# Ten 512-column zero products among the weight products, and an earlier eviction of the keys' latent

**Profile.** The page is one execution under the profiler, slowest core; times in us unless marked ns, Lnnn a source line. Parts: engine busy times, 40 slices in busy tenths (PEclk is TensorE's granted clock), DMA queues, the critical chain, the costliest instruction groups (busy, mean ns, idle before and its releaser), DMA issues.

```text
span 2110.0 us, 41240 instructions
## 1 busy us (share of the span) xinstructions
PE 2079.9 (99%) x17698; PEld 2050.1 (97%) x17698; DVE 1570.1 (74%) x2256; ACT 1030.5 (49%) x1339; POOL 15.4 (1%) x23
## 2 busy tenths in 40 slices
PE   8999999999999999999999999999999999999998
PEld 8999999999999999989999999999999999999998
DVE  7988798697686888887756786778866676666656
ACT  6444444444454566654567566544443344334443
POOL 1000000000000000000000000000000000000000
PEclk9999999999999999999999999999999999999999
DMA  7898888889674787677654755578866666666663
GB/s 269 297 340 289 296 304 299 272 293 327 219 247 130 261 288 264 204 254 283 199 155 121 199 157 165 186 237 310 305 188 183 192 184 190 185 185 190 186 185 120
DMA packets 248749, 483.01 MB, mean 229 GB/s; under 512 B 26347, under 2 KB 59735, under 8 KB 248311
## 3 DMA queue, kind: packets, MB, share of 16 engines
q1 hardware_dynamic: 247807, 480.16, 70.0%
q0 software_dynamic: 528, 0.15, 0.0%
q10 hardware_dynamic: 232, 0.06, 0.0%
HBM read 478.17 MB, written 8.44 MB: 231 GB/s over the span
## 4 chain that ended last, share of the span: by engine, by line
PE 96%; DVE 3%; DMA 1%; ACT 0%; issue 0%; SPq 0%; DVEq 0%; ACTq 0%
PE acc L1929 90%; PE side L1929 2%; PE sums L1929 2%; PE sums L2204 1%; DMA mod_raw<-in_w_mod 1%; DVE mod_raw L1193 0%; DVE w_lo L1205 0%; PE acc L2064 0%; DVE tmp L1260 0%; DVE h_lo L1275 0%; DMA x_tok<-in_x 0%; PE sums L2012 0%; ACT h_hi L721 0%; DVE m_prob L1600 0%; DVE h_lo L1625 0%
## 5 line engine op out<-in xcount | busy, mean ns | idle before, releaser
L1205 DVE TENSOR_TENSOR w_lo<-raw,w_hi 128x1024 fp32r<-128x1024 f32 x681 | 830.8, 1229 | 427.9 <-ACT w_hi L637 420.5
L637 ACT ACTIVATE w_hi<-raw 128x1024 fp32r<-128x1024 f32 x681 | 718.5, 1059 | 846.7 <-PE acc L1929 746.6
L1929 PE MATMUL acc<-h_hi,w_hi 128*128 128x256 f32 x3600 | 865.9, 282 | 9.9 <-DVE kq L1519 4.6
L1929 PE MATMUL acc<-h_lo,w_hi 128*128 128x256 f32 x3600 | 857.4, 280 | 0.0
L1929 PEld LDWEIGHTS acc<-h_hi,w_hi 128*128 128x128 f32 x3600 | 681.1, 190 | 20.9 <-issue 13.0
L1929 PEld LDWEIGHTS acc<-h_lo,w_hi 128*128 128x128 f32 x3600 | 680.4, 190 | 0.1
L1929 PE MATMUL acc<-h_hi,w_lo 128*128 128x256 f32 x3600 | 494.4, 280 | 0.0
L1929 PEld LDWEIGHTS acc<-h_hi,w_lo 128*128 128x128 f32 x3600 | 453.1, 190 | 0.0
L1193 DVE SCALAR_TENSOR_TENSOR mod_raw<-mod_raw,silu_row 128x1024 f32<-128x1024 f32 x192 | 234.2, 1220 | 17.4 <-DMA mod_raw<-in_w_mod 17.4
L1929 PE MATMUL acc<-f_hi,w_hi 128*128 128x256 f32 x704 | 169.8, 281 | 0.0
L1929 PE MATMUL acc<-f_lo,w_hi 128*128 128x256 f32 x704 | 169.7, 281 | 0.0
(11 more groups left out here) (338 smaller groups left out, 2111.7 us busy)
## 6 DMA issues: line engine op xcount, KB each, us to landing
mod_raw<-in_w_mod SPq DMA_DIRECT2D x192, 512.0 KB, 6.3
raw<-in_w_up SPq DMA_DIRECT2D x176, 512.0 KB, 3.8
raw<-in_a_w_in SPq DMA_DIRECT2D x128, 512.0 KB, 5.2
raw<-in_w_down SPq DMA_DIRECT2D x88, 512.0 KB, 4.3
raw<-in_a_w_out SPq DMA_DIRECT2D x64, 512.0 KB, 5.3
raw<-in_w_in SPq DMA_DIRECT2D x52, 512.0 KB, 3.7
raw<-in_b_w_in SPq DMA_DIRECT2D x40, 512.0 KB, 5.1
raw<-in_a_w_group SPq DMA_DIRECT2D x32, 512.0 KB, 5.3
```

What stands on the lines that cost most here:

```text
L637: last = act.activation(w_hi[s][:, :], raw[s][:, :], ACT.Copy)
L1205: last = dve.tensor_tensor(w_lo[s][:, :], raw[s][:, :], f32(w_hi[s][:, :]), ALU.subtract)
L1929: return pe.matmul(o, lhsT, rhs, start=start, stop=stop, skip_group_check=True)
```

**Old kernel.**

| what | value |
|---|---|
| time, median of 2 runs (lowest, highest) | 2121.35 us (2111.98, 2130.71) |
| profiled execution, its span | 2111.78 us, 2110.0 us |
| TensorE matmul, busy | 2079.9 us (99%) |
| TensorE weight load, busy | 2050.1 us (97%) |
| VectorE, busy | 1570.1 us (74%) |
| ScalarE, busy | 1030.5 us (49%) |
| chain that ended last, by engine | PE 96%, DVE 3%, DMA 1% |
| mean granted TensorE clock | 0.991 |

**Reference program.**

```python
h = rmsnorm(x, norm_g)                       # pooling mixer: 2048 -> 8192, pooled, gated, 4096 -> 2048
proj = h @ w_in; u, gate = proj[..., :W_A], proj[..., W_A:]
y = jnp.einsum('bsgc,gcd->bsgd', pooled, w_group).reshape(B, S, W_A) * scale
x = x + (y * jax.nn.silu(gate)) @ w_out
...
ckv = rmsnorm(x, kv_norm_g) @ kv_w_a         # keys' latent (512) and 64 rope columns
c = rmsnorm(ckv[..., :KV_LORA], kv_latent_g)
proj = rmsnorm(x, norm_g) @ w_in             # queries' latent (512) and gates
x = x + (o * jax.nn.silu(gate)) @ w_out
...
mod = c_act @ w_mod + b_mod                  # 2048 -> 6 * 2048, one row
x = x + g1 * (jnp.concatenate([out_a, out_b], axis=-1) @ w_out)
u, g = jnp.split(h @ w_up, 2, axis=-1)       # 2048 -> 2 * 5632
x = x + g2 * ((jax.nn.silu(conv(u)) * g) @ w_down)
```

**Patch.** A tile of zeros, 128x128, is set once by VectorE. `gemm` gets an argument `long_at`: ahead of that slab TensorE multiplies the zero tile with 512 columns of the moving operand and adds the zeros to the first bank of the set in use. This is done ten times: once in the first mixer projection, at the start of the last two mixer outputs, in the latent attention's output projection, in the second block's output projection, and five times in the feed-forward network. The eviction of the keys' latent moves ahead of the last two low parts of the norm. `MOD_PACE` has other points between slabs 241 and 336.

```diff
-MOD_PACE = (... (214, 104), (241, 104), (285, 128),
-            (294, 128), (314, 148), (324, 148), (336, 160), (IN2_AT + 115, 160), (IN2_AT + 163, 192))
+MOD_PACE = (... (214, 104), (241, 104), (300, 138),
+            (312, 138), (336, 160), (IN2_AT + 115, 160), (IN2_AT + 163, 192))
...
+        zero = low("zero", [P, P], F32R)
...
+            dve.memset(f32(zero[:, :]), 0.0).then_inc(zero_set, 1)
...
                 if j < 6:
                     split(1)
-            dve.wait_ge(inv_spread, keys_inverse)
-            link(dve.tensor_copy(rms_inv[:, :], rms_sum))
-            inv4 = rms_inv[:, :].unsqueeze(1).broadcast_to([P, 4, TOK])
+                if j == 5:
+                    dve.wait_ge(inv_spread, keys_inverse)
+                    link(dve.tensor_copy(rms_inv[:, :], rms_sum))
+                    inv4 = rms_inv[:, :].unsqueeze(1).broadcast_to([P, 4, TOK])
+                    s = product(8)
+                    taken(dve.tensor_tensor(kq[0][:, :, :], acc[s][:, :, :], inv4, ALU.mult))
...
-            s = product(8)
-            taken(dve.tensor_tensor(kq[0][:, :, :], acc[s][:, :, :], inv4, ALU.mult))
...
+            def long_product(a, x_hi):
+                pe.wait_ge(zero_set, 1)
+                mm(a[:, 0:2, :].rearrange("p b t -> p (b t)"), zero[:, :], x_hi[:, 0:2, :].rearrange("p k t -> p (k t)"))
...
+                    if s == long_at:
+                        long_product(a, x_hi)
...
-                    gemm(4, hi, lo, four, before=gated)
+                    gemm(4, hi, lo, four, before=gated, long_at=1 if g >= GROUPS - 2 and m == 0 else None)
...
-                        gemm(8, h_hi, h_lo, four, before=h_ready(0))
+                        gemm(8, h_hi, h_lo, four, before=h_ready(0), long_at=1 if g == 0 else None)
...
-            a1 = gemm(8, h_hi, h_lo, four, before=mixed_second, parts=range(7))
+            a1 = gemm(8, h_hi, h_lo, four, before=mixed_second, parts=range(7), long_at=6)
...
-                gemm(4, h_hi, h_lo, four, before=before)
+                gemm(4, h_hi, h_lo, four, before=before, long_at=3 if m == 0 else None)
...
-                    gemm(8, h_hi, h_lo, four, before=before,
+                    gemm(8, h_hi, h_lo, four, before=before, long_at=7 if before and m == 0 else 4 if m == 1 and ffs.total() % 4 == 0 else None,
                          opening=32 if before and m == 0 else None)
```

More of the change, by code:

```diff
@@ L140 @@
 MOD_SUM_BLOCK = 3
-MOD_PACE = ((16, 0), (62, 32), (74, 32), (122, 64), (134, 64), (188, 96), (202, 96), (214, 104), (241, 104), (285, 128),
-            (294, 128), (314, 148), (324, 148), (336, 160), (IN2_AT + 115, 160), (IN2_AT + 163, 192))
+MOD_PACE = ((16, 0), (62, 32), (74, 32), (122, 64), (134, 64), (188, 96), (202, 96), (214, 104), (241, 104), (300, 138),
+            (312, 138), (336, 160), (IN2_AT + 115, 160), (IN2_AT + 163, 192))
 def mod_due(n):
@@ L373, in two_block_kernel @@
         hi_tile_ready = sem("hi_tile_ready")
+        zero_set = sem("zero_set")
         sq_added = sem("sq_added")
@@ L1959, in open_slab, with gemm @@
                         mm(a[0:rows, i, :], lo[:, kk, c0:c0 + rows], x_hi[:, kk, :])
-            def gemm(n_slabs, x_hi, x_lo, tiles, k=SLAB_K, n=SLAB_N, before=None, x0=0, between=None, a=None, parts=None, opening=None):
+            def gemm(n_slabs, x_hi, x_lo, tiles, k=SLAB_K, n=SLAB_N, before=None, x0=0, between=None, a=None, parts=None, opening=None, long_at=None):
                 if a is None:
```

**Estimate beforehand.** TensorE, busy 99% of the span, was taken as the bound; gains of 25, 3, about half of 4.6, and 4 us, less 2.5 us for long products, led from 2111.8 to 2080 us, range 2066 to 2110.

**Effect.** The kernel now needs 0.86% more time.

The changed kernel takes 2117.95 us (median of 27 runs, 2096.47 to 2122.97), the kernel before 2110.18 us (26 runs, 2082.82 to 2133.54); the ratio is 1.0086, with a 95% interval of 1.0056 to 1.0115. The forecast was 2080 us: the change makes the kernel slower, by less than 1%. The times of before fall into groups, nine of 26 between 2082 and 2087 us, fourteen between 2106 and 2120, three above 2130, while 25 of the 27 after lie between 2115 and 2123. The ratio leaves out runs over 1.5% above the fastest of their kernel, five of before and none of after; over all runs the means are 2104.5 and 2117.4 us, 0.6% apart.

What follows compares the result with a forecast made beforehand.

Steps and rivals of the forecast that it cites:

- the two paces: TensorE's matmul intervals at the same granted clock: 113.7 ns in the first long stretch, 117.8 ns from output projection through feed-forward.
- the 4.1: Nanoseconds per product the forecast took as the pace difference, multiplied by 6192 products for a gain of 25 us.
- the first stretch: The first long run of matmuls on the chain before the change: 5448 products in 619.69 us, 113.7 ns each.
- the slow 40 us around 550 us: A slow part with 172 products per 20 us instead of 179, counted among two shorter stretches gaining 3 us.
- The other short stretch: 336 products just before output projection and feed-forward, 39.79 us at 118.4 ns each, expected to turn fast.
- the 3 us: Gain forecast for the two shorter slow stretches together, the 336 products and the 40 us around 550 us.
- a long product lets the weight loads get ahead: Read from twelve 512-column products followed by 264 at 114.2 ns; the ten new ones, costing 2.5 us, should do the same.
- the last stretch: Output projection and feed-forward, 6192 products in 729.52 us, 117.8 ns each; forecast to gain 25 us.
- The strongest way to the other side: Long products don't set the pace, or flip the fast first stretch slow, 22 us: about 2136 us; slower by over 2%: 0.03.
- The earlier eviction: Before query latents: forecast to take back about half of a 4.6 us wait on the chain.
- The new pace of modulation tiles: Forecast to remove most of a 5.65 us DMA wait on the chain, an estimated 4 us.
- the run at 2130.7 us: The other run of the kernel before, beside the profiled 2111.8 us; guessed to have had a slow first stretch.

**Why the prediction was wrong.**

The main cause of the measured time: a product of 512 columns that meets the fast pace of TensorE throws it into the slow one, and the first of the ten does that 42.6 us into the kernel. From there to the third mixer output some 4400 products follow at 117.8 ns instead of 113.3, and the same product starts 20.3 us later than before at 540 us. With that one long product taken out the stretch was fast again in the traced run (179 products per 20 us) and the kernel took 2102.7 us instead of 2118.0; with all ten taken out it took 2099.4 us.

- That the two paces are a state of TensorE that lasts until something disturbs it, worth 4 ns a product at the same granted clock of 1.00: right in the main. Wherever long products are few, products follow at 113.3 or at 117.8 ns for hundreds of microseconds. The difference is 4.45 ns; the 4.1 came from the mean of the first stretch, which has 384 slow products in it.
- That the slow 40 us around 550 us are this state too, so that a long product could mend them: not borne out. The slow pace begins there with the first product whose moving operand is the tile `y_mid`, which holds the input of the third mixer output, and in the kernel before it ends right behind the last:

```profile
539.12 0.84 PE L1929 MATMUL acc<-pool_hi,w_lo 128*128 128x256 f32 x6
539.80 0.28 PE L1929 MATMUL acc<-y_mid_hi,w_hi 128*128 128x256 f32 x1
...
584.32 0.87 PE L1929 MATMUL acc<-y_mid_hi,w_lo 128*128 128x256 f32 x6
585.03 0.28 PE L1929 MATMUL acc<-y_hi,w_hi 128*128 128x256 f32 x1
```

In all six traces the 384 products that read this tile follow at 117.8 ns on average, and none of the ten long products that stood among them (one, one and eight, in three kernels) changed that. No run changed the tile alone, so that it is the tile is argued and not shown. The other short stretch, 336 products, stayed slow as well (40.02 us), so none of the 3 us came.
- That a long product lets the weight loads get ahead and so sets the fast pace: wrong, and this step decided the sign. It rested on one place where twelve 512-column products were followed by the fast pace. Read product by product, the trace of the kernel before didn't say even that (start, length, work):

```profile
1195.21 0.39 PE L1929 MATMUL acc<-w_hi,lat_lo 128*128 128x512 f32 x1
1195.44 0.28 PE L1929 MATMUL acc<-h_hi,w_hi 128*128 128x256 f32 x1
...
1197.33 1.10 PE L1929 MATMUL acc<-h_hi,w_lo 128*128 128x256 f32 x8
1198.36 0.93 PE L1929 MATMUL side<-ki_dup,proj 64*128 64x128 f32 x8
...
1201.16 1.07 PE L1929 MATMUL acc<-h_hi,w_lo 128*128 128x256 f32 x8
```

Behind the last 512-column product 24 products of 256 columns follow at the slow pace (the first 16 in 1.89 us, 118 ns each); the fast one begins only behind eight small products that stand next. With 200 long products in the kernel, 64 of the 65 that met the fast pace left the slow one; of the 135 that met the slow pace 62 left the fast one and 73 the slow one. Where the first are common, the same operation that mends a slow stretch spoils a fast one. The starts of the trace also say that no lead is built up: at either pace a weight load begins 2 to 5 ns after the product ahead of it has begun, also when that is one of the ten long products, and in the steady stream its own product follows 110 ns later at the fast pace and 114 to 115 ns later at the slow one. The Trainium skill, "TensorE: Matmul & The Clock Gate", section "Back-to-back issue gap", says that the spacing in a stream of loads and products is set by both operations; the trace agrees, with 3 to 4 ns from product to load and 110 ns from load to product at the fast pace. The same section gives N ÷ 2.4 + 2.5 ns for an isolated product, an estimate of 109.2 ns for 256 columns; in this stream it is 113.3 or 117.8.
- That the last stretch would gain 25 us: it gained 9. In the changed kernel it fell into the fast pace by itself a few us after its start, ahead of any of its five long products. The first of them, at 1384 us, threw it into the slow pace, the one at 1444 us turned that fast, the one at 1706 us slow again, and the other two left it slow. So the fast pace held for some 280 of 730 us.
- The strongest way to the other side, named with 2136 us, was that the first stretch is flipped for 22 us. That is what happened: 20.3 us, 0.5 of it ahead of the first long product; the time is lower because the other parts gave something back. By its 0.03 for slower by over 2% the forecast took this for unlikely.
- The earlier eviction, priced at 2 us: right in kind, too small. The wait of 4.6 us ended, and in that part of the trace 6.6 us went; the granted clock there (660 to 680 us) was 0.91 before and 1.00 after.
- The new pace of modulation tiles, priced at 4 us: 8.3 us went around the last pair of heads, but the tiles then came due in the latent attention's output projection, where TensorE waits 7.1 us for VectorE behind a tile's DMA of 6.70 us and then runs in 20 us at a mean granted clock of 0.85 of 2.4 GHz, between its levels of 1.2 and 2.4; together 10.3 us, so that it cost 2 us instead of giving 4. With all long products taken out and only the eviction and the new pace left the kernel took 2099.4 us against 2110.3 before, ratio 1.0003 (0.9946 to 1.0061): no difference that can be told, and no run parts the two.
- The spread of times was given too little weight. The forecast guessed that the run at 2130.7 us had a slow first stretch, yet reckoned from the profiled one as the case. The kernel before takes 2083 to 2087 us in nine of 26 runs. The distances of its groups, about 26 and 20 us, are near what the slow pace costs in the last and the first stretch (6192 and 4523 products times 4.45 ns, 28 and 20 us), so the two seem to fall into either pace from run to run; only one run, fast in the first and slow in the last, was traced. The changed kernel takes about 2118 us in 25 of 27 runs, as it would if its first long product made the first stretch slow each time.

What stays open: why the stream has two stable paces, and why the products that read `y_mid` are slow. A long product is also not the only thing that ends the fast pace: one ordinary product that came late did so twice (gaps of 167 ns at 1505.5 us in the kernel without the first long product, of 243 and 226 ns at 1508 us in the one with short products), and three other delays of this kind didn't. Whether a long product turns a slow stream fast seems to hang on a nanosecond: in the kernel with 200 of them the gaps into and out of it add to 350 ns where it did and, outside `y_mid`, mostly to 349 ns where it didn't. That is a pattern in the starts, and no run here shows what makes it.

**What to carry to other kernels.**

Count products per microsecond in equal stretches, beside busy share and granted clock: TensorE was 99% busy at clock 1.00 and still lost 4% of its pace in whole stages. When a stream has two stable paces, one event that a better pace followed doesn't say what the event does; look at the very next products and at what else stands in between, then put the event in many times and count what it meets and what it leaves. And look at the scatter of the times of the kernel before first: groups 20 to 26 us apart say that the profile shows one case of several.

**What the runs showed of the hardware that was not expected.**

- fp32r products with 128x128 weights and 256 columns, each with a weight load of its own, repeat every 113.3 ns or every 117.8 ns at a granted clock of 1.00, and either pace lasts: some 4520 products in a row at the one (27 to 540 us of the kernel before), 6192 at the other. The load takes 187 to 188 ns from start to end at the fast pace; at the slow one every third load takes 192.
- One product of 512 columns in the fast stream changed it to the slow one 64 times in 65, one of 256 columns in none of 5, though both load the same zero tile. With the 256 columns at all ten places the kernel took 2081.7 and 2087.1 us.
- In the slow stream the outcome of a 512-column product can repeat exactly: at equal distances in the mixer it went slow to slow, then slow to fast, each time in the same order, up to the products that read `y_mid` at 575 us.
- The 384 products that read the tile `y_mid` follow at 117.8 ns in all six traces, also where all products ahead of them follow at 113.3.
